# Expert rows fetched by an indirect transfer instead of selected by matmuls, a sixteenth weight buffer, and a reordered routing stage

## The chip, the core and the metric

One core of one Trainium2 chip. The metric is the device time of one execution in microseconds (us). The core has a matmul engine (TensorE, PE in the profile, with PEld for its weight loads), VectorE (DVE), ScalarE (ACT), GpSimd (POOL) and SyncE (SP). Data come from HBM through 16 DMA engines; SP issues the weight loads on one queue, POOL issues the small loads and the stores on another.

## The reference

Two layers over 320 tokens (256 of a prompt, 64 of a running stream) of width 1024. Layer 0 mixes tokens by differential attention, layer 1 by forgetting attention; each ends with a mixture of experts: one of four groups by softmax, then the two best of that group's four experts. All in float32.

```python
def hier_moe(t, w_group, b_group, w_expert, b_expert, w_gate, w_up, w_down):
    group_prob = softmax(t @ w_group + b_group)
    p_top, g_idx = lax.top_k(group_prob, 1)
    expert_logits = (t @ w_expert + b_expert).reshape(n, N_GROUPS, EXPERTS_PER_GROUP)
    ...                     # the two best of the chosen group: top_vals, expert_id
    w_sel = softmax(top_vals) * p_top
    gates = sum(w_sel[..., None] * one_hot(expert_id, N_EXPERTS))
    for e in range(N_EXPERTS):
        hid = silu(t @ w_gate[e]) * (t @ w_up[e])
        y = y + gates[:, e:e + 1] * (hid @ w_down[e])

# each layer:
x = x + mixer(rms_norm(x, norm_mix[i]))          # ends with the product o @ w_out
x = x + hier_moe(rms_norm(x, norm_ffn[i]), ...)
```

## The kernel before

Every engine runs a program written out by hand, ordered by semaphores; each engine works its own instructions off in order. The tokens stand in three tiles of 128 rows (`TILES`); the last holds 64 rows, and its product with `w_out` is made in two sets of 64 rows that are added afterwards (`low_out`).

*Weights.* All large weights come as units of 128 partitions x 2048 floats (1 MB). `plan()` gives every unit a buffer ahead of time: 6 raw buffers (`w_raw`), 4 that hold the high parts in attention (`w_more` otherwise), and 5 (`w_extra`) that lie over attention's tensors: 15 `SLOTS`. It takes the buffer that is free first, and SP loads the units strictly in the order in which they are used. Before each load it waits until the buffer's last tenant has been used (`units_used`). One expert needs 6 units: two halves each of gate, up and down. In layer 0, ahead of the down units of the seventh pair, SP loads four units of the next layer's input projection (`load_in(1, range(2))`), and buffers are kept back for those and their high parts.

*Routing.* `out_tile(t)` makes the attention output's product for tile t. VectorE adds it to x (`add_out`), ACT sums its squares (`square_mid`), POOL forms the root (`rms`), and VectorE writes the normed h2 (`norm`). TensorE transposes h2 (`transposes(... h2 ...)`), ACT copies the transposes (`copy_h2T`), TensorE makes 20 logits a token (`logits`). About 25 small VectorE instructions choose group and experts; TensorE counts each token's place in its expert's list (`ranks`); VectorE makes from it a matrix of zeros and ones (`build_pick`) that selects 64 slots per expert (`CAP`). `stay_busy(bank, n)` issues n matmuls whose results nobody reads.

*Experts*, in 8 pairs, two experts at a time in the two column halves of TensorE. For each pair `gather(i)` multiplies the pick matrix by h2, split into high and low parts (`h2_hi` by ACT, `h2_lo` by VectorE, `low_parts`): 12 matmuls into two banks. ACT and VectorE copy them (`copy_slots`) to `x_slots`, TensorE transposes that (`transpose_slots`), both engines copy again (`slots_T`) to `xT`. Then come the products: `into(i, "g", 0)`, `into(i, "u", 1)`, `down(i)`, and `back(i)`, which adds the results to the tokens' rows by the transposed pick matrix (`slots`, `copy_pickT`, `add_back`). The gather of pair i + 1 stands between gate and up of pair i, its transposes between up and down, and `back(i - 1)` beside them. What an expert's 64 slots don't hold is done by a further path after the loop, behind `OV[l]["flag_ready"]`.

Of the kernel before, what the change touches and what calls it, by code (L numbers as in the profile page):

```python
# [29 lines left out]
P = 128  # L30
# [19 lines left out]
RAW, HI, EXTRA = 6, 4, 5  # L50
# [13 lines left out]
BACK = [3, 0, 5]  # L64

# [4 lines left out]
C_WIDTH = C_PRIO + EXPERTS + 1  # L70
# [5 lines left out]
def constants():  # L76
# [11 lines left out]
    c[:, C_PRIO:C_PRIO + EXPERTS] = np.arange(EXPERTS, 0, -1)  # L88
    dist = np.zeros((P, BIAS), np.float32)
# [72 lines left out]
def build(nc, A):  # L162
    with ExitStack() as ctx:
# [103 lines left out]
        more_at = [k_past_at, kT_past_at, qT_at, kT_new_at, v_new_at]  # L267
# [13 lines left out]
        x_slots = sb("x_slots", [P, D], offset=gain_at + 4 * D)  # L281
        pick = sb("pick", [P, TILES, GSLOTS], F32R)
# [5 lines left out]
        const_r = sb("const_r", [P, 3 * P], F32R, offset=gain_at + 4 * D)  # L288
        before_r, ones_r = const_r[:, 0:P], const_r[:, 2 * P:3 * P]
# [5 lines left out]
        h2_lo = sb("h2_lo", [P, TILES, D], F32R, offset=h_at)  # L295
        h2_hi = sb("h2_hi", [P, TILES, D], F32R, offset=qk_at)
# [34 lines left out]
        def link(eng, which, ins):  # L331
# [18 lines left out]
            o_hi=6, o_lo=6, out_done=2, low_out_moved=1, x_mid=3,  # L350
            sq1=3, rstd1=3, h_ready1=3, tr1=6, ev1=6, h2hi=4, h2lo=3, logits=1, logit_sb=2, gexp=2, selected=1, ranks=2,
            routed=1, pick_ready=5, gathered=16, slots_act=8, slots_dve=8, slots_tr=16, x_act=8, x_dve=8, pT_done=8, pickT_ready=8, slot_gated=8, silu_done=8,
# [101 lines left out]
        OVER_SLOTS = [RAW + HI + i for i in range(EXTRA)] + [4]  # L454
# [5 lines left out]
        def _(sp):  # L460
# [20 lines left out]
            def load_experts(l):  # L481
                attention_over = False
                for i in range(MPAIRS):
                    for kind in "gud":
# [38 lines left out]
        def _(pool):  # L523
# [35 lines left out]
            for l in range(2):  # L559
# [89 lines left out]
                rms(B, "sq1", "rstd1")  # L649

# [11 lines left out]
        def _(act):  # L662
# [9 lines left out]
            for l in range(2):  # L672
# [198 lines left out]
                def copy_h2T(t):  # L871
                    for half in range(2):
# [3 lines left out]

                square_mid(0)
                square_mid(1)
                wait_out(act, l, 2)
                act.wait_ge(L["v_stored"], B["v_stored"] + 16 * TILES)  # L880
# [7 lines left out]
                A_(const_r[:, :], cst[:, C_BEFORE:C_BEFORE + 3 * P], ACT.Copy).then_inc(L["h2hi"], 1)  # L888
# [5 lines left out]

                def copy_slots(i):
                    act.wait_ge(L["gathered"], B["gathered"] + 2 * i + 1)
                    A_(x_slots[:, 0:F], ps[:, 5, :], ACT.Copy).then_inc(L["slots_act"], 1)
# [17 lines left out]
                copy_slots(0)  # L915
                slots_T(0)
                copy_pickT(0)
                for i in range(MPAIRS):
# [5 lines left out]
                    if i + 1 < MPAIRS:  # L924
                        copy_slots(i + 1)
                        slots_T(i + 1)
                    elif l == 0:
# [1011 lines left out]
```

## Time and profile before

| | |
|---|---|
| Median of 3 runs | 1042.7 us (1040.01 to 1045.47) |
| Profiled execution | 1042.3 us, of which the span of the trace is 1040.5 |
| Busy share of the span | PE 94%, PEld 59%, DVE 42%, ACT 30%, POOL 11% |
| Moved | 260.30 MB, mean 250 GB/s |
| Granted TensorE clock | 0.974 of full speed, mean |

The span is what the trace covers; 1.8 us of the execution lie around it. A busy share is a mean over stages with different limits, so stages are read apart. The two expert phases lie at about 257 to 490 us and 806 to 1036 us; each is preceded by some 28 us of routing, counted from the end of the last `out_tile`.

### The profile page before, as it was taken

What the parts mean: (1) busy time and instruction counts of PE and PEld (TensorE: products, weight loads), DVE (VectorE), ACT (ScalarE), POOL (GpSimd) and SP (SyncE); (2) the same over time, 40 slices, a digit from 0 to 9 for tenths busy, and PEclk for the clock granted to TensorE, in tenths of its full rate; (3) what the DMA queues carried; (4) which work ended last, traced back from release to release, by engine and by line L of the source; (5) the groups of instructions that cost most, each with busy time, mean ns of one, the idle gap of its engine ahead of it and who ended that gap; (6) DMA issues with size and microseconds to landing.
All of it is one profiled execution on the core that took longest, in us unless ns stands there. A gap on an engine that the chain in (4) does not pass through costs nothing.

```text
span 1040.5 us, 12144 instructions
## 1 busy us (share of the span) xinstructions
PE 974.9 (94%) x4789; PEld 609.8 (59%) x4789; DVE 434.9 (42%) x883; ACT 312.9 (30%) x612; POOL 113.6 (11%) x148
## 2 busy tenths in 40 slices
PE   4999999898999999988989999999798999999997
PEld 3777666686444444433767777776687444444443
DVE  4666467435122312227366525465625122213223
ACT  4544667323111111124244433343313111111110
POOL 5234123200000000001213310100000000000000
PEclk9999989899999999999899999999799999999999
DMA  9735612534999999997233521311555899999991
GB/s 294 267 122 176 196 43 60 196 149 186 368 421 421 421 421 420 357 420 265 81 122 102 192 80 31 107 45 52 204 232 231 328 420 419 421 422 420 420 414 58
DMA packets 53339, 260.30 MB, mean 250 GB/s; under 512 B 5088, under 2 KB 5328, under 8 KB 28704
## 3 DMA queue, kind: packets, MB, share of 16 engines
q1 hardware_dynamic: 47824, 242.64, 59.0%
q0 software_dynamic: 5456, 16.83, 5.4%
q8 instruction: 42, 0.69, 0.3%
q14 instruction: 17, 0.14, 0.0%
HBM read 252.88 MB, written 6.57 MB: 249 GB/s over the span
## 4 chain that ended last, share of the span: by engine, by line
PE 85%; DVE 7%; ACT 3%; DMA 2%; issue 1%; POOL 1%; SPq 0%; DVEq 0%; POOLq 0%
PE ps L1375 21%; PE ps L1391 11%; PE ps L967 7%; PE ps L968 6%; PE ps L969 6%; PE ps L1340 3%; PE ps L1341 2%; PE ps L1404 2%; PE ps L1020 2%; PE ps L1021 2%; PE ps L1196 2%; PE ps L1405 2%; PE ps L1136 2%; PE ps L1192 2%; PE ps L1350 1%; PE ps L1122 1%
## 5 line engine op out<-in xcount | busy, mean ns | idle before, releaser
L1375 PE MATMUL ps<-w_raw,xT 128*64 128x512 f32 x408 | 174.1, 594 | 0.4 <-issue 0.4
L1375 PE MATMUL ps<-w_extra,xT 128*64 128x512 f32 x376 | 131.5, 594 | 4.0 <-DMA w_raw<-in_moe_w_gate 1.3
L1491 DVE TENSOR_TENSOR w_lo<-w_raw,w_hi 128x2048 fp32r<-128x2048 f32 x36 | 82.1, 2288 | 44.6 <-ACT w_hi L670 44.5
L967 PE MATMUL ps<-w_hi,hT_hi 128*128 128x512 f32 x224 | 94.7, 423 | 3.8 <-DVE w_lo L1491 3.1
L1391 PE MATMUL ps<-w_raw,hidT 128*64 128x512 f32 x216 | 96.0, 595 | 0.0
L968 PE MATMUL ps<-w_lo,hT_hi 128*128 128x512 f32 x224 | 90.2, 403 | 0.0
L969 PE MATMUL ps<-w_hi,hT_lo 128*128 128x512 f32 x224 | 90.1, 402 | 0.0
L1375 PEld LDWEIGHTS ps<-w_extra,xT 128*64 128x64 f32 x376 | 40.8, 137 | 82.3 <-issue 82.3
L1375 PE MATMUL ps<-w_more,xT 128*64 128x512 f32 x240 | 88.4, 593 | 0.0
L670 ACT ACTIVATE w_hi<-w_raw 128x2048 fp32r<-128x2048 f32 x36 | 68.4, 1910 | 42.0 <-PE ps L1021 39.3
L1391 PE MATMUL ps<-w_extra,hidT 128*64 128x512 f32 x184 | 71.1, 595 | 0.0
L1848 DVE TENSOR_TENSOR x<-x,ps 128x1024 f32<-128x1024 f32 x48 | 57.0, 1219 | 12.6 <-PE ps L1405 12.6
L1825 DVE COPY x_slots<-ps 128x512 f32<-128x512 f32 x16 | 11.1, 692 | 118.5 <-PE ps L1341 118.5
L1843 DVE TENSOR_TENSOR y_lo<-ps,y_hi 128x512 fp32r<-128x512 f32 x32 | 22.1, 692 | 90.7 <-ACT y_hi L913 90.6
L1375 PEld LDWEIGHTS ps<-w_raw,xT 128*64 128x64 f32 x408 | 53.0, 137 | 10.3 <-issue 10.3
L1375 PEld LDWEIGHTS ps<-w_more,xT 128*64 128x64 f32 x240 | 27.2, 137 | 53.7 <-issue 53.7
L1872 DVE SCALAR_TENSOR_TENSOR hid<-hid,slot_gate,ps 128x512 f32<-128x512 f32 x16 | 12.0, 747 | 103.9 <-PE ps L1375 103.9
L967 PEld LDWEIGHTS ps<-w_hi,hT_hi 128*128 128x128 f32 x224 | 43.4, 194 | 15.2 <-DVE w_lo L1491 3.5
L901 ACT ACTIVATE xT<-ps 128x512 f32<-128x512 f32 x16 | 9.6, 598 | 134.7 <-PE ps L1350 134.7
L1391 PE MATMUL ps<-w_more,hidT 128*64 128x512 f32 x112 | 49.7, 595 | 0.1
L969 PEld LDWEIGHTS ps<-w_hi,hT_lo 128*128 128x128 f32 x224 | 43.3, 193 | 10.3
L968 PEld LDWEIGHTS ps<-w_lo,hT_hi 128*128 128x128 f32 x224 | 43.5, 194 | 8.3
(290 smaller groups left out, 1771.1 us busy)
## 6 DMA issues: line engine op xcount, KB each, us to landing
w_extra<-in_moe_w_up SPq DMA_DIRECT2D x28, 1024.0 KB, 13.0
w_raw<-in_moe_w_gate SPq DMA_DIRECT2D x27, 1024.0 KB, 10.6
w_raw<-in_moe_w_down SPq DMA_DIRECT2D x27, 1024.0 KB, 11.2
w_raw<-in_moe_w_up SPq DMA_DIRECT2D x24, 1024.0 KB, 12.4
w_extra<-in_moe_w_down SPq DMA_DIRECT2D x23, 1024.0 KB, 13.2
w_extra<-in_moe_w_gate SPq DMA_DIRECT2D x19, 1024.0 KB, 11.7
w_more<-in_moe_w_gate SPq DMA_DIRECT2D x18, 1024.0 KB, 12.8
w_raw<-in_fox_w_in SPq DMA_DIRECT2D x16, 1024.0 KB, 5.4
```

Source lines behind the costliest of these rows:

```text
L670: A_(w_hi[:, U.hslot, :], w_raw[:, U.slot, :], ACT.Copy).then_inc(hi_ready, 1)
L967: mm(out, a_hi, b_hi, start=start, stop=False)
L968: mm(out, a_hi, b_lo, start=False, stop=False)
L969: return mm(out, a_lo, b_hi, start=False, stop=stop)
L1020: mm(acc(b, t), a_hi[:, kb, ts], hi[:, k, :], start=(kb == 0), stop=False)
L1021: ins = mm(acc(b, t), a_hi[:, kb, ts], lo[:, k, :], start=False, stop=(kb == KB - 1))
L1340: mm(ps[:, 5 + c, :], pick[:, t, cols], h2_hi[:, t, c * F:(c + 1) * F], start=(t == 0), stop=False)
L1375: ins = mm(ps[j * CAP:(j + 1) * CAP, bank, :], xT[:, i % 2, kb, j * CAP:(j + 1) * CAP], buffer(U.slot)[:, k * F:(k + 1) * F], start=(kb == ...
L1391: ins = mm(ps[j * CAP:(j + 1) * CAP, 3 + c, :], hidT[:, fb, j * CAP:(j + 1) * CAP], buffer(U.slot)[:, k * D + c * F:k * D + (c + 1) * F], ...
L1491: v.tensor_tensor(w_lo[:, U.slot, :], w_raw[:, U.slot, :], w_hi[:, U.hslot, :].bitcast(F32), ALU.subtract).then_inc(lo_ready, 1)
L1843: v.tensor_tensor(y_lo[:, cs], ps[:, 3 + c, :], y_hi[:, cs].bitcast(F32), ALU.subtract).then_inc(L["y_lo"], 1)
L1848: v.tensor_tensor(x[:, t, :], x[:, t, :], ps[:, BACK[t]:BACK[t] + 2, :].rearrange("p b n -> p (b n)"), ALU.add).then_inc(L["x_added"], 1)
```

## The change

- *Gather by rows.* The split of h2 into high and low parts, `gather` and `copy_slots` go. POOL stores h2's three tiles to a tensor in HBM (`h2_rows`) as they become ready. `row_sums(i)`, three matmuls of two columns, adds up for every slot the number of the row that the pick matrix selects (`rows_r` holds the numbers counted from the end, so that an empty slot reads the last row, `NO_ROW`). VectorE turns that into an index (`slot_rows`), and POOL fetches the 128 rows of 4 KB for a pair by one indirect transfer into `x_slots`. `row_sums(i + 1)` stands where `gather(i + 1)` stood; `transpose_slots(i + 1)` moves to the middle of `down(i)`, `slots_T(i + 1)` behind `copy_pickT` and `take_gates`.
- *Sixteenth buffer.* The room of `h2_hi` becomes `w_extra5` (`EXTRA` 5 to 6). The transposed h2 (`h2T`) lies there in routing, so SP's first load into this buffer in each layer waits for the logits.
- *Routing.* `h2T` moves to that room; the first tile's transposes come ahead of `out_tile(2)`; the last tile's sums are made by column halves (`move_low`, `add_last`); ACT and VectorE each copy half of the transposes of tiles 1 and 2. The six keep-busy calls between the logits go, and two blocks of eight come around `slots(0)`, behind the first row sums.
- The path for full experts reads h2 itself and a copy of the transposes (`h2T_again`).

```diff
-RAW, HI, EXTRA = 6, 4, 5
+RAW, HI, EXTRA = 6, 4, 6
+    c[:, C_ROW:C_ROW + 2 * TILES:2] = NO_ROW - (np.arange(TILES)[None] * P + i[:, None])
-        more_at = [k_past_at, kT_past_at, qT_at, kT_new_at, v_new_at]
+        more_at = [k_past_at, kT_past_at, qT_at, kT_new_at, v_new_at, qk_at]
-        h2T = sb("h2T", [P, KB, TOK])
+        h2T = sb("h2T", [P, KB, TOK], offset=qk_at)
+        h2_rows = [nc.dram_tensor(f"h2_rows{i}", (TILES * P, D), F32, kind="Internal").ap() for i in range(2)]
-        h2_lo = sb("h2_lo", [P, TILES, D], F32R, offset=h_at)
-        h2_hi = sb("h2_hi", [P, TILES, D], F32R, offset=qk_at)
...
# SP, load_experts
+                                if U.slot == SLOTS - 1 and not gate_over:
+                                    gate_over = True
+                                    sp.wait_ge(L["logits"], BEFORE[l]["logits"] + 1)
                                 load_unit(U, src_moe(l, 2 * i + j, kind, half))
...
# POOL
                 rms(B, "sq1", "rstd1")
+                for t in range(TILES):
+                    pool.wait_ge(L["h_ready1"], B["h_ready1"] + t + 1)
+                    pool.dma_start(h2_rows[l][t * P:(t + 1) * P, :], h2[:, t, :]).then_inc(L["h2_stored"], 16)
+                pool.wait_ge(L["h2_stored"], B["h2_stored"] + 16 * TILES)
+                for i in range(MPAIRS):
+                    pool.wait_ge(L["slot_rows"], B["slot_rows"] + i + 1)
+                    if i == 0:
+                        pool.wait_ge(L["ranks"], B["ranks"] + 2)
+                    else:
+                        pool.wait_ge(L["slots_tr"], B["slots_tr"] + 2 * i)
+                    pool.indirect_dma_start(x_slots[:, :], None, h2_rows[l][:, :], bass.IndirectOffsetOnAxis(ap=slot_row[:, i % 2:i % 2 + 1], axis=0)).then_inc(L["rows_landed"], 16)
...
# ACT
                 square_mid(0)
                 square_mid(1)
-                wait_out(act, l, 2)
-                A_(low_out[:, :, :], ps[DEC:P, 4:6, :], ACT.Copy).then_inc(L["low_out_moved"], 1)
                 copy_h2T(0)
+                move_low(0)
+                move_low(1)
                 square_mid(2)
-                copy_h2T(1)
-                copy_h2T(2)
-                for t in range(TILES):
-                    A_(h2_hi[:, t, :], h2[:, t, :], ACT.Copy).then_inc(L["h2hi"], 1)
+                copy_h2T(1, (0,))
+                copy_h2T(2, (0,))
...
-                    if i + 1 < MPAIRS:
-                        copy_slots(i + 1)
-                        slots_T(i + 1)
...
                     if i + 1 < MPAIRS:
                         copy_pickT(i + 1)
+                        slots_T(i + 1)
...
# TensorE
                 out_tile(1)
+                transposes(B, h2, "h_ready1", "tr1", tiles=(0,), spread=True)
                 out_tile(2)
-                transposes(B, h2, "h_ready1", "tr1", tiles=(0, 1), spread=True)
+                transposes(B, h2, "h_ready1", "tr1", tiles=(1,), spread=True)
...
                 logits(0)
-                stay_busy(7, 6)
                 logits(1)
                 transposes(B, h2, "h_ready1", "tr1", tiles=(2,), spread=True)
                 stay_busy(7, 2)
...
-                def gather(i):
...
+                def row_sums(i):
+                    pe.wait_ge(L["pick_ready"], B["pick_ready"] + (1 if i == 0 else i // 2 + 2))
+                    out = ps[:, ROWS_BANK[min(i, 1)], 0:2]
+                    for t in range(TILES):
+                        ins = mm(out, pick[:, t, i % 2 * P:i % 2 * P + P], rows_r[:, t, :], start=(t == 0), stop=(t == TILES - 1))
+                    ins.then_inc(L["row_sums"], 1)
                 def transpose_slots(i):
-                    pe.wait_ge(L["slots_act"], B["slots_act"] + i + 1)
-                    pe.wait_ge(L["slots_dve"], B["slots_dve"] + i + 1)
+                    pe.wait_ge(L["rows_landed"], B["rows_landed"] + 16 * (i + 1))
+                    if i >= 2:
+                        pe.wait_ge(L["x_added"], B["x_added"] + 3 * (i - 1))
...
# in down(i)
                     for half in range(2):
+                        if half == 1 and i + 1 < MPAIRS:
+                            transpose_slots(i + 1)
...
-                gather(0)
-                transpose_slots(0)
-                slots(0)
+                row_sums(0)
+                stay_busy(4, 8)
+                slots(0)
+                stay_busy(4, 8)
+                transpose_slots(0)
                 for i in range(MPAIRS):
...
                     into(i, "g", 0)
                     if i + 1 < MPAIRS:
-                        gather(i + 1)
+                        row_sums(i + 1)
...
                     into(i, "u", 1)
...
                     if i + 1 < MPAIRS:
-                        transpose_slots(i + 1)
+                        pe.wait_ge(L["slot_rows"], B["slot_rows"] + i + 2)
...
# VectorE
+                def add_last(b):
+                    cs = slice(b * F, (b + 1) * F)
+                    dve.wait_ge(units_used, OUT[l][2 * b + 1].end)
+                    link(dve, "dve", v.tensor_tensor(x[0:DEC, 2, cs], x[0:DEC, 2, cs], ps[0:DEC, 4 + b, :], ALU.add))
+                    dve.wait_ge(L["low_out_moved"], B["low_out_moved"] + b + 1)
+                    return v.tensor_tensor(x[0:DEC, 2, cs], x[0:DEC, 2, cs], low_out[:, b, :], ALU.add)
...
+                add_last(0)
+                add_last(1).then_inc(L["x_mid"], 1)
+                copy_h2T(1)
+                norm(B, "rstd1", 1, l, h2, "h_ready1", tiles=(2,))
+                copy_h2T(2)
...
-                low_parts(0)
-                low_parts(1)
...
-                low_parts(2)
...
+                def slot_rows(i):
+                    dve.wait_ge(L["row_sums"], B["row_sums"] + i + 1)
+                    v.tensor_scalar(slot_row[:, i % 2:i % 2 + 1], ps[:, ROWS_BANK[min(i, 1)], 0:1], -1.0, float(NO_ROW), ALU.mult, ALU.add).then_inc(L["slot_rows"], 1)
...
                     if i + 1 < MPAIRS:
                         take_gates(i + 1)
+                        slots_T(i + 1)
```

## Rows read from the trace of the kernel before

**Rows 1.** The page: GB/s in 40 slices; POOL's queue (packets, MB, share); issues.
```profile
GB/s 294 267 122 176 196 43 60 196 149 186 368 421 421 421 421 420 357 420 265 81 122 102 192 80 31 107 45 52 204 232 231 328 420 419 421 422 420 420 414 58
...
q0 software_dynamic: 5456, 16.83, 5.4%
...
w_raw<-in_fox_w_in SPq DMA_DIRECT2D x16, 1024.0 KB, 5.4
```

**Rows 2.** The chain that ended last: start us, us, what.
```profile
257.42 7.09 PE ps L1375 x32
...
305.70 7.02 PE ps L1391 x32
...
334.51 7.02 PE ps L1391 x32
...
478.86 7.07 PE ps L1391 x32
...
806.40 7.09 PE ps L1375 x32
...
1023.08 7.07 PE ps L1391 x32
```

**Rows 3.** Timeline of SP's issues in routing and at layer 0's first expert product.
```profile
223.99 0.33 SPq L472 DMA_DIRECT2D w_raw<-in_moe_w_up  x1
...
229.93 0.44 SPq L472 DMA_DIRECT2D w_more<-in_moe_w_gate  x1
261.11 0.33 SPq L472 DMA_DIRECT2D w_raw<-in_moe_w_gate  x1
```

**Rows 4.** Transfers of 224 to 262 us: GB/s in 40 slices.
```profile
GB/s 9 172 328 414 423 440 423 431 440 414 431 440 423 414 423 414 431 431 414 423 431 431 207 26 17 0 0 0 0 0 0 0 0 0 0 0 0 0 0 0
```

**Rows 5.** Windows: busy us of each engine, granted clock, DMA share, GB/s.
```profile
420.00:430.00 10.00, 10.00 (x50) 3.81 (x50) 3.46 (x6) 1.69 (x3) 0.00 (x0) 1.00 0.75 279
...
1010.00:1020.00 10.00, 10.00 (x48) 3.42 (x45) 0.37 (x1) 0.60 (x1) 0.00 (x0) 1.00 0.45 185
...
468.00:472.00 4.00, 2.67 (x14) 0.92 (x12) 4.00 (x2) 1.70 (x1) 0.00 (x0) 1.00 1.02 424
...
24.00:34.00 10.00, 9.51 (x44) 7.60 (x43) 3.14 (x3) 4.14 (x4) 0.95 (x1) 1.00 1.04 398
```

**Rows 6.** Timeline of TensorE in layer 0's expert phase.
```profile
319.51 0.50 PE L1340 MATMUL ps<-h_hi,pick 128*128 128x512 f32 x1
...
322.46 0.64 PE L1375 MATMUL ps<-w_more,xT 128*64 128x512 f32 x1
...
471.70 3.65 PE L1375 MATMUL ps<-w_extra,xT 128*64 128x512 f32 x16 [1.33 <-DMA w_extra<-in_moe_w_up]
```

**Rows 7.** Timeline of layer 0's routing: start us, us, engine, line, operation.
```profile
234.16 1.28 DVE L1496 SCALAR_TENSOR_TENSOR h<-x,stat,gain 128x1024 f32<-128x1024 f32 x1 [2.13 <-POOL stat L557]
...
238.00 1.12 PE L994 MATMUL ps<-cst,h 128*128 128x128 f32 x8
...
239.84 1.96 PE L1294 MATMUL ps<-w_router,h2T 128*128 128x20 f32 x16
...
241.65 4.56 PE L975 MATMUL ps<-cst 128*128 128x256 f32 x20
...
243.04 0.21 DVE L1773 TENSOR_TENSOR router<-ps,b_router 128x60 f32<-128x60 f32 x1
...
250.04 0.77 PE L1340 MATMUL ps<-h_hi,pick 128*128 128x512 f32 x1 [0.84 <-DVE pick L1799]
...
255.46 1.13 PE L1350 MATMUL ps<-cst,x_slots 128*128 128x128 f32 x8 [0.88 <-DVE x_slots L1825]
```

**Rows 8.** Issues of 0 to 45 us: count, KB each, median us to landing.
```profile
w_raw<-in_diff_w_in SPq DMA_DIRECT2D x8, 1024.0 KB, 17.8
...
k_past<-in_cache_diff_k POOLq DMA_DIRECT2D x2, 256.0 KB, 6.9
...
gain<-in_norm_mix POOLq DMA_DIRECT2D x1, 512.0 KB, 12.3
```

More of the change, by code:

```diff
@@ L64 @@
 BACK = [3, 0, 5]
+ROWS_BANK = [3, 2]
 C_ID, C_IOTA, C_TRI, C_BEFORE, C_AFTER, C_ONE = (i * P for i in range(6))
@@ L69 @@
 C_PRIO = C_VALID + TILES
-C_WIDTH = C_PRIO + EXPERTS + 1
+C_ROW = C_PRIO + EXPERTS
+NO_ROW = TILES * P - 1
+C_WIDTH = C_ROW + 2 * TILES
 KEYS = [128, 256, 576]
@@ L452, in matrix_end @@
             return couple(l, i, kind, 1)[1].end
-        OVER_SLOTS = [RAW + HI + i for i in range(EXTRA)] + [4]
+        OVER_SLOTS = [RAW + HI + i for i in range(EXTRA)]
         block = ctx.enter_context(nc.Block())
@@ L869, in square_mid, with copy_h2T @@
                     A_(h2[:, t, :], x[:, t, :], ACT.Square, accum_out=ss[:, t:t + 1]).then_inc(L["sq1"], 1)
-                def copy_h2T(t):
-                    for half in range(2):
+                def copy_h2T(t, halves=(0, 1)):
+                    for half in halves:
                         i = 2 * t + half
@@ L923, in _ @@
                     A_(hid[:, :], ps[:, 0, :], ACT.Silu).then_inc(L["silu_done"], 1)
-                    if i + 1 < MPAIRS:
-                        copy_slots(i + 1)
-                        slots_T(i + 1)
-                    elif l == 0:
+                    if l == 0 and i == MPAIRS - 1:
                         split_hi(IN[1][0])
@@ L948, in _ @@
                         act.wait_ge(OV[l]["over_tr"], i + 1)
-                        A_(h2T[:, 4 * half:4 * half + 4, t * P:(t + 1) * P], ps[:, i, :].rearrange("p (k n) -> p k n", k=4), ACT.Copy).then_inc(OV[l]["over_act"], 1)
+                        A_(h2T_again[:, 4 * half:4 * half + 4, t * P:(t + 1) * P], ps[:, i, :].rearrange("p (k n) -> p k n", k=4), ACT.Copy).then_inc(OV[l]["over_act"], 1)
                     with act.Fori(0, EXPERTS) as e:
@@ L1434, in _ @@
                     if i >= 1:
-                        back(i - 1, (1,))
-                        if i + 1 < MPAIRS:
-                            pe.wait_ge(L["x_act"], B["x_act"] + i + 2)
-                            pe.wait_ge(L["x_dve"], B["x_dve"] + i + 2)
-                        back(i - 1, (2,))
+                        back(i - 1, (1, 2))
                     if i + 1 < MPAIRS:
@@ L1467, in _ @@
                                     kb = 4 * half + k
-                                    ins = mm(ps[:, bank, :], h2T[:, kb, ts], buffer(OVER_SLOTS[j])[:, k * F:(k + 1) * F], start=(kb == 0), stop=(kb == KB - 1))
+                                    ins = mm(ps[:, bank, :], h2T_again[:, kb, ts], buffer(OVER_SLOTS[j])[:, k * F:(k + 1) * F], start=(kb == 0), stop=(kb == KB - 1))
                                 ins.then_inc(OV[l]["over_used"], 1)
@@ L1746, in add_out @@
-                    ins.then_inc(L["x_mid"], 1)
-                for t in range(TILES):
-                    add_out(t)
-                    if t == 0:
-                        dve.wait_ge(gain_loaded[l][1], 16)
-                        if l == 0:
-                            dve.wait_ge(small_loaded, 16 * SMALL)
-                    norm(B, "rstd1", 1, l, h2, "h_ready1", tiles=(t,))
-                def low_parts(t):
-                    dve.wait_ge(L["h2hi"], B["h2hi"] + t + 1)
-                    v.tensor_tensor(h2_lo[:, t, :], h2[:, t, :], h2_hi[:, t, :].bitcast(F32), ALU.subtract).then_inc(L["h2lo"], 1)
@@ new lines, in copy_h2T @@
+                def copy_h2T(t):
+                    dve.wait_ge(L["tr1"], B["tr1"] + 2 * t + 2)
+                    v.tensor_copy(h2T[:, 4:8, t * P:(t + 1) * P], ps[:, 2 * t + 1, :].rearrange("p (k n) -> p k n", k=4)).then_inc(L["ev1_dve"], 1)
+                add_out(0)
+                dve.wait_ge(gain_loaded[l][1], 16)
+                if l == 0:
+                    dve.wait_ge(small_loaded, 16 * SMALL)
+                norm(B, "rstd1", 1, l, h2, "h_ready1", tiles=(0,))
+                add_out(1)
@@ L1848, in add_back @@
                         v.tensor_tensor(x[:, t, :], x[:, t, :], ps[:, BACK[t]:BACK[t] + 2, :].rearrange("p b n -> p (b n)"), ALU.add).then_inc(L["x_added"], 1)
-                copy_slots(0)
+                take_gates(0)
                 slots_T(0)
-                take_gates(0)
                 for i in range(MPAIRS):
@@ L1890, in _ @@
                 with dve.If(flag_v > 0):
[L1891 to L1892 removed]
                     v.tensor_scalar(t16, pos, float(CAP), None, ALU.is_gt).then_inc(OV[l]["over_done"], 1)
[L1894 removed]
+                    dve.wait_ge(OV[l]["over_done"], 1)
                     v.tensor_tensor(over_gate[:, :, :], gate16, t16, ALU.mult).then_inc(OV[l]["over_done"], 1)
                     with dve.Fori(0, EXPERTS) as e:
[L1897 removed]
+                        dve.wait_ge(OV[l]["over_done"], e + 2)
                         v.tensor_copy(over_col[:, :], over_gate[:, :, bass.ds(e, 1)].rearrange("p t e -> p (t e)")).then_inc(OV[l]["over_done"], 1)
[L1899 removed]
+                        dve.wait_ge(OV[l]["over_done"], e + 3)
                         for t in range(TILES):
```

69 lines of the change are left out of this document (26 added, 43 removed).

## The prediction

> **What bounds the kernel now.** I read the slices first: in each layer's expert phase the transfers run at 414 to 422 GB/s, slice after slice, with one of 357 in layer 0, and nowhere else for long [rows 1]. Then the chain of waits: it is TensorE nearly throughout, and the down product starts every 28.8 us (305.70, 334.51) [rows 2]. Put side by side, these say more than either. A pair of experts needs 12 units of 1.0486 MB; at 421 GB/s a unit takes 2.49 us and the pair 29.9 us. TensorE takes 28.8. So the phase is balanced: the transfers lose 1.1 us per pair on TensorE and live on the 15 units loaded ahead.
>
> The windows and SP's issues show where that lead comes from and where it ends. Eight units are issued from 223.99 to 229.93, while the last output passes free their buffers; they have moved by about 246, and then nothing moves until the first expert product frees a buffer at 261.11 [rows 3, 4]. From there the transfers stay at the plateau to the phase's end, but for a short gap at 420 to 430 [rows 5]. In layer 0, which also loads four units of the next layer, TensorE catches up with them: at 471.70 it has waited 1.33 us for a weight [rows 6], and the last down product ends at 478.86 + 7.07 = 485.93 [rows 2]. In layer 1 the transfers finish near 1014 (185 GB/s over 1010 to 1020 is 4.4 us of plateau) [rows 5] and TensorE ends alone at 1023.08 + 7.07 = 1030.15 [rows 2]. Relief of TensorE is therefore worth nothing in layer 0 and at most what the transfers leave in layer 1.
>
> **Gather off TensorE.** The 12 gather matmuls and their switch take 319.51 to 322.46, 2.95 us per pair [rows 6]. Three two-column matmuls replace them (0.4 us, by the routing sums' size; no row has this shape; between nothing and a third of the old price). Seven of a layer's eight gathers stand between products, so TensorE needs 28.8 - 2.95 + 0.4 = 26.3 us per pair, 3.6 us less than the weights alone. The copies of x_slots on ACT and DVE go too; both engines were off the path. Moving the slot transposes into the middle of down, and their copies behind take_gates, changes no work: the copies (about 0.7 us) are covered by the second half of down, 3.5 us; without that cover they would cost 0.7 us a pair. The transposes now wait for the landed rows and for the sums of the pair before; queued behind them on TensorE is the second half of down, and behind that the next pair. The sums are three adds of 1.2 us that VectorE begins before down does, so they are done; the rows are a rival below.
>
> **What comes in.** Each indirect transfer brings 128 rows of 4 KB, 0.524 MB, on POOL's queue, eight a layer: 4.19 MB that TensorE used to select from its own SBUF. At the plateau one is 1.25 us. POOL's queue so far moved 16.83 MB in 5.4% of 1040.5 us [rows 1], 56.2 us, at which rate one is 1.75 us. With 2 KB rows SP's and POOL's queues together still moved 398 GB/s [rows 5], so I take 1.3 us: rows of 4 KB are nearer to that than to the small pieces that POOL's queue mostly moved. Below 1.25 would need engines that are not full. The Trainium skill speaks against the change here (DMA: Bandwidth & Descriptors, "Issuing engines are not separate DMA queues"): transfers started from different engines share the same 16 DMA engines. The trace agrees, since the two queues together stay under the plateau of the one [rows 1, 5]. By that page's figure of 436 GB/s one gather would be an estimated 1.2 us, and the sum below would fall by under 2 us.
>
> Storing h2 costs 1.57 MB per layer, written from POOL at about 234 to 239; before, weights were moving then, now nothing does (next part), so I cost it at nothing; if it overlapped it would be 3.7 us of transfer time a layer.
>
> **The sixteenth buffer.** By plan()'s order slot 15 holds the eighth unit of each layer, and its wait for the logits stands in SP's one queue. Behind it are the eight units that used to be issued from 223.99 on. They now all wait, so nine units start when the logits end. Who waits for them: the first pair's last up unit and its down products, needed from about 268 and 274 on. With a fixed 2.8 us from issue to use (a lone unit takes 5.4 [rows 1], less its 2.6 of movement) the nine and one gather are in by 239.9 + 2.8 + 9 x 2.49 + 1.3 = 266.4. Before, the sixteenth unit, issued at 261.11, was in at 261.11 + 2.8 + 2.49 = 266.4. The buffer's gain is spent by the wait: zero, between a loss of nothing and a gain of 2.5 us a layer.
>
> **Routing.** The first tile's transposes go ahead of the last tile's passes and delay these by 1.0 us; the sums by halves give that back (two halves of about 0.7 behind the last pass for two adds of 1.2), so h2's last tile is ready at 234.16 + 1.28 = 235.4 as before [rows 7]. But its transposes were issued only at 238.00, behind keep-busy matmuls and the second tile's logits. Those logits now start when ACT has squared the last tile and copied its half, at 233.9, and take 1.9; transposes 1.0 to 236.8, copies by both engines 0.7, keep-busy in between; the logits of the last tile end at 237.8 + 2.0 = 239.8, for 239.84 + 1.96 = 241.8 [rows 7]. VectorE, which then still wrote low parts of h2, began at 243.04; it can begin at 239.9, 3.1 us earlier. The first row sums stand where the gather stood: 250.04 - 3.1 = 246.9. Then two blocks of eight keep-busy matmuls at 0.456 each (20 records, ten matmuls, in 4.56 [rows 7]) and the slots' second step of 1.0: 247.3 + 3.65 + 1.0 + 3.65 = 255.6 before the transposes can start, which began at 255.46. So the first product stays at 257.6 (before 257.42 [rows 2]). The first row numbers are ready at 247.5 and POOL issues at about 248; beside a deep SP queue 256 KB from POOL landed in 6.9 us, the last of a series in 12.3 [rows 8]. I take 6.9, in time; 12.3 would move the first product to 262.3, of which 2.4 us are free, because the transfers are then still busy with the nine: 2.5 us a layer.
>
> **The sum**, by the transfers, which now end each layer. Layer 0: 239.9 + 2.8 + 93 units x 2.494 (231.9; 89 of this layer, four of the next, these with 2 KB rows, 0.6 more) + 8 x 1.3 (10.4) = 485.6, and half a down product, 3.5: 489.1, against 485.93, +3.2. Layer 1, 549.0 later (806.40 against 257.42 [rows 2]): 788.9 + 2.8 + 89 x 2.494 (221.9) + 10.4 + 3.5 = 1027.5, against 1030.15, -2.6. Together +0.6 on the profiled execution's span of 1040.5, with 1.8 around it: 1042.3 + 0.6, **1043 us**. The profiled execution lies 0.4 under the median of the runs, 1042.7.
>
> **Rivals.**
> *The gather rides along.* If its bytes cost no transfer time, the layers end 10.4 us earlier each: 1022. For it: nothing but the possibility that SP's queue, not the 16 engines, limits at 421. Against it: the engines' busy share was 1.02 in a window of the plateau, at 424 GB/s [rows 5]. To be faster by over 0.5% it must cost under 0.95 us; a quicker release of SP by the logits, or a shorter fixed part, adds a little. Together 0.20.
> *The gather costs more than its bytes.* At 1.75 us each, 16 x 0.45 = 7.2 more: 1050. It decides from about 1.6 on. For it: the rate of POOL's queue so far [rows 1]; against it: the 398 GB/s of the mix. The first gather's lateness (+5.0 for both layers, 1048) goes with it. 0.26.
> *A gather comes late in the loop.* TensorE asks for its rows in the middle of down. With pairs at 31.2 us the cover from row sums to there is some 19 us. Were POOL's transfers served after all that SP has queued (17.8 us a unit at the start), 25 us would cost 5.6 x 14 = 78: 1121. But at the start POOL's 256 KB landed in 6.9 us while SP's units took 17.8 [rows 8]. The Trainium skill says the same (DMA: Bandwidth & Descriptors, "Queues, rings and completion order"): an engine takes its queues in turn, packet by packet. 0.04.
> *TensorE's clock falls in the waits,* which come now from the fifth pair on. It was granted full (1.00, 2.4 GHz) while TensorE worked 2.67 of 4 us in just such waits [rows 5]. It is inside the ranges above.
> *TensorE remains the bound:* 7 x 2.55 = 17.9 us less a layer, 1007; it needs weights faster than the plateau, and I give it nothing of its own.
>
> **Chances.** About 0.5% is what a measurement of this kernel can tell from no change: 1037.5 to 1047.9. My forecast, transfers at the plateau with the gather in them, has 0.50 and a range of its own of 1038 to 1048. Faster 0.20, same 0.50, slower 0.30 (the costly gather and the late one). The range for 8 in 10 is 1034 to 1053: below it the free ride, above it gathers at 1.9 us and more, or late ones.
>
> **What would show it.** Transfers idle from about 207 to 240 but for h2's stores, nine units issued in a row at the logits, then the plateau without a gap; TensorE waiting for weights in the later pairs of both layers, some 1.5 us in front of each half product, with the down products 31 us apart at the end; last down products ending near 489 and 1027.5 plus whatever layer 0 shifts; first product near 257.6; row landings before the transposes. I am wrong if down products stay 26 to 29 us apart to the end of layer 1, if the gather occupies its queue for over 1.6 us, if TensorE waits for the rows inside down, or if the eight units are issued before the logits.

## The result, and the profile after

Five runs of the changed kernel took 1045.0 to 1055.57 us, median 1052.9, against 1042.7: ratio 1.0091, 95% interval 1.0063 to 1.0119. The change made the kernel 0.9% slower. The profiled execution took 1055.57 us with a span of 1053.8, so it lies 2.7 above the median; the trace before lies 0.4 under its own. Of the 13.3 us between the two profiled executions some 3 are therefore this one's own. Within one kernel the runs with the lower mean granted clock tend to be the longer ones (of these five, 1045.0 at 0.967 and 1051.8 to 1055.6 at 0.960 to 0.961), so a single trace can lie several us from its kernel's median.

The page of the changed kernel, slices of GB/s and POOL's queue (packets, MB, share of the engines' span):

```profile
GB/s 295 260 120 175 192 61 41 204 48 341 421 421 420 420 421 420 407 422 267 81 120 80 174 116 30 72 70 33 181 187 280 420 420 421 421 420 421 421 422 174
...
q0 software_dynamic: 8624, 28.37, 8.0%
```

Against [rows 1], the three slices ahead of layer 0's plateau read 48, 341 and 421 for 149, 186 and 368: the transfers stop until the logits and then run on, with no gap in the phase (407 is where the next layer's units move). In layer 1 the plateau lasts a slice longer. POOL's queue moved 11.54 MB more. SP's issues show where the transfers stopped (timeline: start us, us, what, count; one line can span a wait):

```profile
192.44 49.12 SPq L479 DMA_DIRECT2D w_extra<-in_moe_w_up  x4
241.60 0.43 SPq L479 DMA_DIRECT2D w_raw<-in_moe_w_down  x1
...
263.85 0.80 SPq L479 DMA_DIRECT2D w_raw<-in_moe_w_up  x2
```

The fourth of the first line is slot 15's unit. It goes out at 241, and with it the eight that went out from 223.99 to 229.93 before [rows 3]. The chain that ended last, beside [rows 2]:

```profile
249.54 8.59 DMA x_slots<-h_rows,slot_row
260.16 7.09 PE ps L1390 x32
...
303.86 3.58 PE ps L1408 x16
...
330.60 3.58 PE ps L1408 x16
...
478.74 5.05 PE ps L1390 x16
...
487.32 7.07 PE ps L1408 x32
...
820.04 7.09 PE ps L1390 x32
...
1027.95 5.23 PE ps L1390 x16
...
1036.70 7.07 PE ps L1408 x32
```

The down products now start 26.74 us apart in the early pairs (28.81 before), as TensorE was relieved, and yet the last one ends 8.5 us later in layer 0. Four points of the chain, in this trace and in those of the experiments, tell where each kernel's time lies (start of a layer's first product and of its last down product, us):

| kernel | first, L0 | last down, L0 | first, L1 | last down, L1 | span | median |
|---|---|---|---|---|---|---|
| before | 257.42 | 478.86 | 806.40 | 1023.08 | 1040.5 | 1042.7 |
| the change | 260.16 | 487.32 | 820.04 | 1036.70 | 1053.8 | 1052.9 |
| e1 last slot | 260.56 | 484.41 | 813.73 | 1026.61 | 1044.0 | 1042.3 |
| e2 fifteen buffers | 258.18 | 484.25 | 816.68 | 1031.95 | 1049.4 | 1050.4 |
| e3 one gather | 260.97 | 477.26 | 811.25 | 1016.53 | 1034.0 | 1032.2 |
| e4 tail busy | 260.16 | 486.35 | 818.10 | 1032.51 | 1048.9 | 1052.0 |
| e5 last slot, busy | 258.48 | 482.06 | 808.66 | 1021.28 | 1038.4 | 1040.5 |
| e6 twelfth slot, busy | 257.65 | 484.18 | 817.12 | 1031.23 | 1048.3 | 1044.8 |
| e7 change, busy | 259.53 | 483.87 | 813.11 | 1027.09 | 1044.5 | 1047.1 |
| e8 = e5, skip | 256.42 | 480.27 | 808.23 | 1020.28 | 1037.6 | 1036.6 |
| e9 change, skip | 260.13 | 482.53 | 815.19 | 1026.96 | 1044.1 | 1043.4 |
| e10 = e8, tail busy | 258.67 | 481.52 | 812.05 | 1025.57 | 1042.6 | 1042.6 |
| e11 = e8, eight calls | 256.56 | 478.12 | 805.92 | 1017.91 | 1035.3 | 1037.9 |

The changed kernel loses 2.7 us up to the first product, 5.7 in layer 0's experts, 5.2 between the layers (routing of layer 1 in it) and nothing in layer 1's experts. In layer 0's routing the loss is in this timeline, beside [rows 7]:

```profile
229.97 1.86 PE L1315 MATMUL ps<-w_router,h2T 128*128 128x20 f32 x16
232.53 3.60 PE L1315 MATMUL ps<-w_router,h2T 128*128 128x20 f32 x16 [0.70 <-ACT h2T L897]
...
241.24 0.22 DVE L1791 TENSOR_TENSOR router<-ps,b_router 128x60 f32<-128x60 f32 x1 [2.60 <-PE ps L1315]
...
248.38 5.39 PE L994 MATMUL ps<-cst 128*128 128x256 f32 x16
254.24 3.62 PE L994 MATMUL ps<-cst 128*128 128x256 f32 x16
258.18 1.16 PE L1364 MATMUL ps<-cst,x_slots 128*128 128x128 f32 x8 [0.32 <-DMA x_slots<-h_rows,slot_row]
```

The second tile's logits took 3.60 us where the first's took 1.86: the same 16 matmuls at half the clock, after 0.70 us without work. The first of the two equal keep-busy blocks took 5.39, the second 3.62. The windows give the granted clock (last but two of the columns) for that place and for the phases' ends (two in layer 0, one in layer 1); the line below them is the last half up product of layer 0:

```profile
230.00:240.00 10.00, 9.30 (x53) 8.90 (x51) 3.24 (x4) 2.85 (x6) 2.39 (x5) 0.66 0.40 157
...
450.00:460.00 10.00, 7.43 (x26) 2.96 (x28) 0.12 (x1) 0.56 (x1) 0.00 (x0) 0.61 1.01 420
...
480.00:490.00 10.00, 10.00 (x44) 4.61 (x42) 5.53 (x5) 4.20 (x3) 0.00 (x0) 0.92 0.60 250
...
1030.00:1040.00 10.00, 10.00 (x44) 4.51 (x42) 4.32 (x4) 0.60 (x1) 0.00 (x0) 0.94 0.52 218
...
478.74 5.05 PE L1390 MATMUL ps<-w_extra,xT 128*64 128x512 f32 x16 [2.66 <-DMA w_extra<-in_moe_w_up]
```

250 GB/s over 480 to 490 are 5.9 us of the plateau: layer 0's transfers end at 485.9, and TensorE only at 487.32 + 7.07 = 494.4, 8.5 us later. In layer 1 they end at 1035.1 (218 GB/s are 5.2 us), and TensorE at 1036.70 + 7.07 = 1043.8, 8.6 later.

### The profile page after: what moved, and what is told of

Same layout as the page of the kernel before. It is cut to its first block, busy times and chain, and to the rows that moved or that the text cites. A ratio compares the mean times of both kernels' runs of the same rounds, so it can differ in the third digit from the quotient of the medians.

```text
span 1053.8 us, 11945 instructions
## 1 busy us (share of the span) xinstructions
PE 963.9 (91%) x4685; PEld 594.7 (56%) x4685; DVE 423.8 (40%) x885; ACT 295.6 (28%) x590; POOL 132.0 (13%) x170
## 3 DMA queue, kind: packets, MB, share of 16 engines
q0 software_dynamic: 8624, 28.37, 8.0%
## 4 chain that ended last, share of the span: by engine, by line
PE 71%; DMA 16%; DVE 6%; ACT 3%; issue 1%; POOL 1%; SPq 1%; POOLq 0%; DVEq 0%
PE ps L1390 15%; PE ps L1408 8%; PE ps L986 7%; PE ps L988 6%; PE ps L987 6%; DMA w_more<-in_moe_w_up 6%; DMA w_extra<-in_moe_w_up 4%; DMA w_raw<-in_moe_w_up 3%; PE ps L1039 2%; PE ps L1040 2%; PE ps L1215 2%; PE ps L1155 2%; PE ps L1211 2%; DMA x_slots<-h_rows,slot_row 2%; PE ps L1013 2%; PE ps L1421 1%
## 5 line engine op out<-in xcount | busy, mean ns | idle before, releaser
L1390 PE MATMUL ps<-w_raw,xT 128*64 128x512 f32 x368 | 130.2, 599 | 10.5 <-DMA w_more<-in_moe_w_up 6.4
L1390 PE MATMUL ps<-w_extra,xT 128*64 128x512 f32 x416 | 94.7, 602 | 10.1 <-DMA w_extra<-in_moe_w_up 8.2
L1390 PE MATMUL ps<-w_more,xT 128*64 128x512 f32 x240 | 101.3, 602 | 1.5 <-DMA w_more<-in_moe_w_gate 1.3
L1390 PEld LDWEIGHTS ps<-w_raw,xT 128*64 128x64 f32 x368 | 39.6, 138 | 87.5 <-issue 85.4
L1408 PE MATMUL ps<-w_raw,hidT 128*64 128x512 f32 x176 | 65.5, 598 | 0.1
L671 POOL DMA_INDIRECT x_slots<-h_rows,slot_row x16 | 15.5, 968 | 375.5 <-DVE slot_row L1824 375.5
L1408 PE MATMUL ps<-w_extra,hidT 128*64 128x512 f32 x224 | 53.6, 623 | 8.9 <-DMA w_extra<-in_moe_w_down 8.9
L950 ACT ACTIVATE hidT<-ps 128x512 f32<-128x512 f32 x16 | 9.6, 599 | 150.6 <-PE ps L1451 150.6
L824 ACT ACTIVATE probs<-probs,stat 128x128 f32<-128x128 f32 (+2 forms) x80 | 40.7, 511 | 10.1 <-DVE stat L1646 9.2
L1421 PE MATMUL ps<-y_hi,pickT 128*128 128x512 f32 x96 | 40.9, 426 | 1.6 <-DVE y_lo L1860 1.6
## 6 DMA issues: line engine op xcount, KB each, us to landing
w_extra<-in_moe_w_up SPq DMA_DIRECT2D x30, 1024.0 KB, 15.7
w_more<-in_moe_w_gate SPq DMA_DIRECT2D x18, 1024.0 KB, 26.7
```

The costliest lines, as they stand in the source:

```text
L824: ins = A_(s, s, ACT.Exp, bias=nmx[:, j % 3, c:c + 1], scale=SCALE, accum_out=sm[:, j % 3, c:c + 1])
L1390: ins = mm(ps[j * CAP:(j + 1) * CAP, bank, :], xT[:, i % 2, kb, j * CAP:(j + 1) * CAP], buffer(U.slot)[:, k * F:(k + 1) * F], start=(kb == ...
L1408: ins = mm(ps[j * CAP:(j + 1) * CAP, 3 + c, :], hidT[:, fb, j * CAP:(j + 1) * CAP], buffer(U.slot)[:, k * D + c * F:k * D + (c + 1) * F], ...
L1421: mm(out, pickT[:, i % 2, t, :], y_hi[:, cs], start=True, stop=False)
```

## The experiments

My theory: the expert phase is bound by its transfers, so the rows' 4.2 MB a layer are what the change costs, and the wait for the logits spends the sixteenth buffer. Rivals: the wait itself (the gate) is the loss; the clock that falls in the new waits; a late first gather. Medians are set against 1042.7 of before and 1052.9 of the change; the kernel before, run again beside each set, had medians of 1042.4 to 1043.4.

**e1, the gated buffer filled last.**

```diff
-  since = lambda s: attention + 0.5 if lent(s) and tenant[s] <= begun else tenant[s]
+  since = lambda s: (begun + 0.5 if s == SLOTS - 1 else attention + 0.5) if lent(s) and tenant[s] <= begun else tenant[s]
```

> Slot 15 becomes the last buffer filled ahead (the sixteenth unit), so that only this one waits for the logits and the eight units that the output passes free are issued near 224 and 773 us again. Bytes theory (what the change costs is the rows' 4.2 MB a layer on transfers that end the phase): transfers have all 16 units in before the first product, as they nearly have now by 264, so the gate itself is worth under 1 us a layer; the first gather no longer shares the engines with nine units and lands some 3 us sooner, which moves the first product by at most 2 us a layer: 1049 to 1053 (median after 1052.9). Gate theory (the eight units held back are the loss): the transfers end as much earlier as they start earlier, 17 us less idle a layer of which half is kept, 1036 to 1042.

Measured 1042.3 (ratio to before 0.9991, 0.9975 to 1.0007): 10.6 us less than the change, so "under 1 us a layer" for the gate was wrong. The windows show what ungating does:

```profile
250.00:260.00 10.00, 9.73 (x45) 8.21 (x43) 2.50 (x14) 1.15 (x3) 1.05 (x1) 0.83 0.44 164
260.00:270.00 10.00, 9.44 (x45) 3.83 (x47) 0.62 (x2) 1.82 (x2) 0.97 (x1) 1.00 0.46 170
```

All sixteen units are in, and the engines stand idle for some 12 of these 20 us, until buffers come free at 264.25. In the change the nine units and the gather are 9.96 MB; by the windows 8.8 MB had moved from 240 to 263.85, so they were 2.7 us of plateau short when the first buffer came free. From first product to last down product e1 takes 3.3 us less in layer 0 and 3.8 in layer 1. The plateau itself, counted from VectorE's start on the logits, ends 1.6 and 1.7 us sooner; 1.4 and 1.6 are the half up product of the last pair, which ran in 3.65 us for 5.05 and 5.23, behind a wait for its weights of 1.3 us for 2.66 and 2.53. Another 3.4 lie between the layers, most of it in attention, which the edit does not touch. The first gather landed after 5.0 us for 8.59, as expected, but the two keep-busy blocks were over only at 258.7, and the first product came no sooner.

**e2, fifteen buffers and no gate.** `EXTRA` 6 to 5, the last room out of `more_at`, the wait for the logits out of `load_experts`; the path for full experts, which takes a buffer of its own for each unit, gets the list it had before.

> Fifteen buffers and no wait for the logits: the sixteenth buffer is undone, the gather by rows and the routing stay. Bytes theory: against the change, the sixteenth unit starts after the first product instead of before it (2.5 us later a layer), and the first gather lands sooner (up to 2 us a layer): 1051 to 1056. Gate theory: the wait was the loss, so 1037 to 1043 as before the change.

Measured 1050.4, 0.6 under the range of the bytes theory and far from the gate's. Against e1 it takes 2.2 and 2.4 us more from first product to last down product, about the 2.5 a layer that a buffer is worth. Its first product comes 2.4 sooner, and 3.1 more lie between the layers; the medians differ by 8.1, and what makes up the rest is not shown. Gate and buffer together, then, bring the change nothing that can be measured (1050.4 without, 1052.9 with both; the intervals of the ratios, 1.0042 to 1.0077 and 1.0063 to 1.0119, overlap).

**e3, one gather a layer.** In POOL's loop `range(MPAIRS)` becomes `range(1)`; all pairs wait for the first landing, and the other seven work on the first pair's rows.

> Only the first pair's rows are fetched in each layer; the other seven pairs work on those same rows (the computation of the other pairs is changed). 3.67 MB a layer leave the transfers. Bytes theory: 7 x 1.25 = 8.7 us less a layer, 1034 to 1038. If the time is lost in the routing, in the gate or in the clock, the rows in the loop ride along: 1048 to 1053.

Measured 1032.2, 20.7 less than the change and 10.5 less than before (ratio 0.9895, 0.9881 to 0.9909). The rows don't ride along. From VectorE's start on the logits (241.24 and 801.21; here 239.76 and 788.96) to the last down product it takes 8.6 us less in layer 0 and 7.9 in layer 1 for seven gathers. Of this 1.4 and 1.6 are the clock in the last half up product (3.65 us here). The plateau itself ends 6.0 and 5.1 us sooner, although here the transfers stood idle for 3.1 and 4.1 us before the first buffers came free. Together that is 1.3 us a gather, about its bytes at the plateau (1.25). The 10.5 us against before are what TensorE's relief, the buffer and the new routing are worth together once the transfers are not charged for the rows.

**e4, keep-busy in the last pair's waits** (`stay_busy(7, n)` at the head of `into`'s halves).

> Keep-busy matmuls of 0, 1, 3 and 6 calls (0.46 us each) ahead of the four waits for the last pair's gate and up weights, in both layers, so that TensorE does not idle there. Bytes theory: only the half product after the last wait runs faster (5.05 and 5.23 us now, 3.65 at full clock): 3 us less, 1050. Clock theory (the clock that falls in the waits is most of the loss): 7 us less or more, 1046 and below.

Measured 1052.0. The half product ran in 3.65 us, the last down product came 1.0 us earlier in layer 0, and layer 1's experts took 2.2 us less; the median moved by 1. The clock in the late waits is a small part.

**e7, keep-busy between the logits**, on the change: `stay_busy(7, 2)` between `logits(0)` and `logits(1)`, where six calls had been.

> The changed kernel, gate and all, with only the two keep-busy calls between the first two tiles' logits. Clock theory: the second logits take 1.9 us instead of 3.6, the logits end near 239.9 (241.05), and the nine units behind the gate start 1.2 to 1.7 us sooner a layer: 1049 to 1051. Rival (the second logits wait for ACT and the last tile's norm anyway): no change, 1053.

Measured 1047.1 (ratio to before 1.0044, 1.0025 to 1.0064), 5.9 less than the change, more than forecast; the two intervals just touch, so a part of the 5.9 may be noise. Its timeline:

```profile
232.13 1.86 PE L1315 MATMUL ps<-w_router,h2T 128*128 128x20 f32 x16
233.84 1.11 PE L994 MATMUL ps<-cst 128*128 128x256 f32 x4
234.78 1.87 PE L1315 MATMUL ps<-w_router,h2T 128*128 128x20 f32 x16
...
238.50 1.93 PE L1315 MATMUL ps<-w_router,h2T 128*128 128x20 f32 x16
...
476.80 3.65 PE L1391 MATMUL ps<-w_extra,xT 128*64 128x512 f32 x16 [1.32 <-DMA w_extra<-in_moe_w_up]
```

From the first logits to VectorE's start (240.47) it is 8.3 us; in the change 11.3, before 243.04 - 231.84 = 11.2. In layer 1 it is 8.3 us (785.99 to 794.31), in the change 9.7, before 11.2. Counted so, the reordered routing is worth 2.9 us a layer, and the change gave away all of it in layer 0 and half in layer 1 by the calls that it removed. In layer 0 of this trace the first logits themselves come 2.2 us later than in the change, behind a slower attention, so the logits end only 0.8 us sooner and the plateau 0.7 (485.2). The larger part of layer 0's gain stands at its end: after the plateau TensorE needs 5.7 us for 8.5, since it waits 1.32 us for the last up unit and the half product runs at full clock. Why that wait is shorter here is not shown.

**e5, e1 and e7 together,** with four keep-busy calls behind the slots for eight.

> Slot 15 filled last, as in the run with the last slot (1042.3), and the routing's keep-busy changed: two calls between the logits of the first and the second tile, four instead of eight behind the slots. Theory: the clock halves in the idle 0.7 us between those logits and costs 1.3 to 2.3 us a layer; at full clock the logits end near 240, and the first product comes when the rows have landed, near 257.5 (260.56 before): 3 us a layer, 1035 to 1038. Rival (h2's stores, which stand beside the eight units and land at 250.6, hold the first gather): the first product near 259 and 1039 to 1042.

Measured 1040.5 (ratio 0.9985, 0.9965 to 1.0005), the first product at 258.48: nearer to the second forecast. Here h2's stores do hold the first gather (timeline of POOL):

```profile
251.76 1.05 POOL L671 DMA_INDIRECT x_slots<-h_rows,slot_row  x1 [15.19 <-DMA h_rows<-h]
```

Beside the eight units the stores landed after 12.8 us (median of the three); in the change, with nothing else moving, after 3.8. The prediction's "nothing" for them was right only because of the gate. The rows landed at 251.76 + 4.7 = 256.5, just as the four keep-busy calls ended, so either alone would have held the first product there.

**e6, the gated buffer as twelfth unit** (`attention + 2.5` in place of `begun + 0.5`, else e5).

> The same with slot 15 as twelfth unit instead of the sixteenth: four units are issued ahead of the logits and five behind. If h2's stores are late because eight units share the engines with them, they land near 240, the first gather starts when the row numbers are there (248), and the first product comes near 256.5: 1033 to 1037. If what counts is that the engines idle ahead of the logits, it loses a part of the 10.6 us that the last slot gave back: 1040 to 1044.

Measured 1044.8, the second forecast's number. The gather was issued at 247.21, as hoped, but landed after 8.4 us beside the five held units, and the first product came at 257.65:

```profile
257.65 6.55 PE L1391 MATMUL ps<-w_raw,xT 128*64 128x512 f32 x16 [0.83 <-ACT xT L923]
```

The transfers' later start costs nothing: all sixteen units were in by 255 (layer 1: 815), and the engines then stood idle until the first buffer came free. But TensorE had stood 1.89 us for the rows, and the first half product ran at the lower clock, 6.55 us for 3.65 (5.01 in layer 1), so that buffer came free at 264.26 for e5's 262.17. From first product to last down product e6 takes 2.9 and 1.5 us more than e5; the other 6.3 between the two traces lie between the layers, and e6's profiled execution is itself 5.2 over its median.

**e8, empty slots skipped,** on e5:

```diff
-  bass.IndirectOffsetOnAxis(ap=slot_row[:, i % 2:i % 2 + 1], axis=0))
+  bass.IndirectOffsetOnAxis(ap=slot_row[:, i % 2:i % 2 + 1], axis=0), bounds_check=NO_ROW - 1, oob_is_err=False)
```

> The run with keep-busy and the last slot (1040.5), and the indirect transfers skip empty slots: their index is NO_ROW, and a bound of NO_ROW - 1 leaves such rows out. 320 tokens with two experts each fill at most 640 of a layer's 1024 slots, so at least 384 rows of 4 KB, 1.57 MB a layer, are not moved. Bytes theory: 1.57 / 0.524 x 1.29 = 3.9 us less a layer, 1031 to 1035. If a gather's price is that of the instruction and not of its bytes: 1040, no change.

**e9, the same bound alone on the change.**

> The changed kernel as it is, gate and keep-busy included, with the same bound alone. Bytes theory: 1044 to 1047 (median after 1052.9). Price of the instruction: 1053.

e9 measured 1043.4, 9.5 less than the change. The bytes did go (page of e9), 28.37 - 25.22 = 3.15 MB, 1.573 a layer:

```profile
q0 software_dynamic: 8624, 25.22, 7.4%
```

From first product to last down product the phases are 4.8 and 4.9 us shorter. Counted as in e3, from VectorE's start on the logits, it is 4.9 and 2.7, because in layer 1 the first rows came late (TensorE stood 2.46 us for them); 1.4 and 1.6 of this are the clock in the half up product (3.65 us here). The plateau ends 3.4 and 2.2 us sooner, where 3.9 were forecast; in layer 1 it had a gap of 1.6 us ahead of the first free buffer. That is the bytes theory once more, with 1.1 us for the bytes of a gather in layer 0. Of the 9.7 between the two traces, 2.2 more lie between the layers, ahead of layer 1's logits.

e8 measured 1036.6 (ratio to before 0.9944, 0.9920 to 0.9969), faster than both kernels, but 3.9 under e5 where 7.8 were forecast. In layer 0 the first half product started 2.1 us sooner than in e5 and was over no sooner:

```profile
253.93 1.66 PE L1365 MATMUL ps<-cst,x_slots 128*128 128x128 f32 x8 [1.91 <-DMA x_slots<-h_rows,slot_row]
256.42 6.03 PE L1391 MATMUL ps<-w_raw,xT 128*64 128x512 f32 x16 [0.83 <-issue]
```

TensorE stood 1.91 us for the rows, and the product ran at half clock. In layer 1, where the clock held, the plateau ended 3.1 us sooner after the first product than in e5, but the last pair's second up unit landed only 0.6 sooner; why is not shown.

**e11, e8 with eight calls again behind the slots.**

> The run that skips empty slots, last slot and keep-busy between the logits kept, with eight keep-busy calls again behind the slots instead of four. In that run TensorE stood 1.9 us for the first rows in layer 0, the clock halved, and the first half product took 6.03 us instead of 3.65, so that the buffers came free no sooner than without skipping (262.5 against 262.2). Theory: with eight calls the first half product takes 3.65 us and starts near 257, the first buffer comes free near 260.7: 1 to 2 us less in layer 0 and nothing in layer 1, where the clock had held: 1034 to 1036.5. Rival (the four calls more delay the transposes by what they run): 1037 to 1038.

The mechanism held: 256.56 and 3.65 us, buffers free at 260.26 for 262.51, the last down product at 478.12 for 480.27. The median does not show it: 1037.9 (ratio 0.9963, 0.9939 to 0.9986) against 1036.6, with overlapping intervals. Both beat both kernels; which is better stays open.

**e10, e8 with e4's calls.**

> The first of these with the keep-busy calls ahead of the last pair's weights as well. They took 1.0 us off layer 0's last products and about 2 off layer 1's in their own profile, while the median moved by 1: 1030 to 1034, 1 to 3 less than without them. With fewer bytes TensorE waits less there, so that they may also cost what they run, up to 1 us a layer: no gain then.

Measured 1042.6, 6 us slower than e8, which no part of my theory gives. Layer 0's experts took 1.0 us less than in e8 and layer 1's 1.5 more; 2.3 of the 5.0 between the spans were lost before layer 0's first product, ahead of any call that differs. Nine runs of e8 lie between 1035.7 and 1039.5, twelve of e10 between 1038.0 and 1046.0, so it is not one profile's chance. The time goes with the granted clock: the three shortest runs of e10, 1038.0 to 1038.3, had 0.972 in the mean, and the nine others 0.960 to 0.969; e8's five shortest had 0.970 to 0.972. Why so many runs of this kernel have the lower clock is not settled.

## Why the prediction was right in part and wrong in part

The forecast of no change, 1043, was 10 us short, and the side it gave 0.30 came true. The range, 1034 to 1053, holds the median by 0.1 us, with two of the five runs above it. That is luck: its upper end stood for gathers at 1.9 us or late ones in the loop, and neither happened. Of the signs that were named, the nine units in a row at the logits, the plateau without a gap and the waits for weights (1.31 to 2.66 us in front of the last half products) came; the last down products, forecast to end near 489 and 1027.5, ended at 494.4 and 1043.8.

*The transfers bound both phases: right.* The pairs are 26.7 us apart (26.3 forecast) until the transfers stop them, the plateau has no gap, and e3 and e9 take away bytes and gain about what these need. The forecast end of layer 0's transfers, 485.6, was met within 0.3 us.

*A gather at 1.3 us: right, if anything high.* POOL's queue took 8.0% of 1053.8, 84.3 us, of transfer time for 56.2 before: 28.1 for 11.54 MB more (h2's stores included), 1.28 us for 0.524 MB; e3 gives 1.3 and e9's layer 0 1.1. The rivals of the free ride and of the 1.75 us both fall.

*The sixteenth buffer's gain spent by the wait: right for gate and buffer together* (e2). What I had not drawn from it is that the gate belongs behind the eight units: e1's median is lower by as much as the whole change lost, and of the 9.8 us between its trace and the change's, 7.1 lie in the two phases.

*"Half a down product, 3.5" after the last transfer: the step that failed in both layers.* At 485.9 and 1035.1, where the transfers end, TensorE had not half a down product but 8.5 and 8.6 us of work left. The last weights in order are the down product's, but what TensorE waits for is the up unit ahead of them: from its landing there remain the half up product, the returns of the pair before, and a whole down product, 478.74 to 494.39, 15.7 us. Before it was 471.70 to 485.93, 14.2 [rows 2, 6], so the term could have been read. Of the 5.0 and 5.1 us that were missing, 1.4 and 1.6 are the clock in that half product, and about 1.3 the longer wait in front of it; with neither, in e1 and e7, TensorE still had 5.7 to 6.2 us left.

*The routing: a wrong clock.* I let the logits run in 1.9 us each and put the end at 239.8; the six removed calls had carried the clock over the wait for ACT's copy, and the nine units started 1.3 us later for it; in the keep-busy block it cost more (5.39 for 3.65). With the row landing of 8.59 us instead of 6.9 the first product came at 260.16 instead of 257.6. That lateness was free for layer 0's transfers, as the prediction had reckoned: when the first buffer came free at 263.85 they still had 2.7 us of plateau to move. e7's median puts the price of the missing calls at 5.9 us over both layers, more than the logits' own delay; its trace has most of layer 0's part at the phase's end.

*"The clock falls in the waits: inside the ranges" was too short.* I had looked at the waits for weights, where e4 finds a small part, and not at the routing, nor at the half product behind the last wait.

*Between the layers* I had nothing; the trace has 5.2 us. Layer 1's routing is 1.4 of it (from the last half sum at 790.82 to 820.04, against 778.57 to 806.40). The other 3.8 lie in attention, which the change does not touch; the granted clock is lower there, such as 0.83 over 540 to 560 us where before had 1.00. e1's trace has 1.00 in that window and is 3.4 us shorter between the layers. Why the clock falls in one trace's attention and not in another's stays open; it differs between runs of one kernel too.

In sum, in the forecast's own terms and on the traces: the logits end 1.3 us late in layer 0; from there to the transfers' end it takes 1.0 and 1.1 us less than forecast (244.7 for 245.7, 234.0 for 235.1); the end terms are 5.0 and 5.1 too small; 3.8 lie between layer 0's last product and layer 1's logits; 0.3 less lie behind the last product. That is 12.8 for the 12.7 between 1042.9 and 1055.6, and 10.1 of it is the end term.

## What to carry to other kernels

Work taken from an engine that is not the bound and given to the transfers that are was paid here by its bytes; count these first, and then look which of them are for nothing (here 384 of a layer's 1024 rows, 3.4 and 2.2 us of transfers in the two layers and 9.5 between the medians). A wait in a queue served in order belongs behind everything that does not need it: between the medians the same buffer with the same wait cost 10.6 us more as eighth unit than as sixteenth, 7.1 of it in the phases of the two traces. Where transfers end a phase, count what the engine still has to do after the last one that it waits for, not after the last one of all. Keep-busy matmuls stand for a wait that the next reader does not see; whoever removes them must ask what ran at full clock because of them.

## What the runs showed of the hardware

After 0.70 us without work between two sets of 20-column logits the second set ran at half the clock in layer 0 (window 0.66; 3.60 us for 1.87) and for a part of its time in layer 1 (2.20). With two keep-busy calls of 0.46 us in the gap it took 1.87 in both layers of e7; in layer 1 of e5 the clock fell all the same, right behind that set (transposes 1.95 us for 1.12). TensorE's two levels, 1.2 and 2.4 GHz, show in equal blocks, which run at the lower one for a part or nearly all of their time: 5.39 or 6.75 us for 3.62, 6.03 or 6.55 for 3.65.

A gather of 128 rows, 0.524 MB, landed in 4.4 to 5.0 us when SP's units had all but landed (the first gathers of e1, e2 and e5) and in 7.2 to 9.4 beside SP's backlog (the change, median 8.8); h2's stores in 3.8 with nothing else moving and in 12.8 beside eight units. SP's units, though, landed in medians up to 27.2 us in the same phase. The Trainium skill (DMA: Bandwidth & Descriptors, "Queues, rings and completion order") says that a DMA engine takes its queues in turn, a packet at a time; the trace agrees, since POOL's transfers overtake what SP has queued (8.8 us beside 27.2) but are slowed by it (8.8 for 4.4 to 5.0).

With many loads outstanding SP's own issue gets long, and no transfer rate is lost: four loads took 11.15 us to issue from 379.47 on, at 420 GB/s over 378 to 392, where two had taken 0.80 at 263.85.
